# Up chunks of the expert layers on ScalarE's DMA queue, and a gather that reads x in its own order

## The edit

Two things are changed. First, the loads: the helpers that ask for chunks take the engine as an argument, and the two up chunks of blocks 2 to 7 of each layer are asked for by ScalarE, right after it has formed the silu of the block before, and before it copies out its half of the next gathered rows. Gate and down chunks, and all chunks of the first two blocks, stay on SyncE's queue, which skips the others. Second, the gather reads 512 neighbouring values of x for each half. The reordering for the turn is now made by VectorE's copy out of PSUM (the same number of copies in seven blocks of eight, four instead of two in the first of a layer), and both halves of the turn wait for all copies, so that both stand behind the turn of the activations.

```diff
+            place = y_sb[:, HALF * h:HALF * (h + 1)] if q % QUADS else (M[:, 4096:4608], M[:, 512:1024])[h]
+            return place.rearrange("s (k p) -> s k p", k=KD // 2)
+
+        def copies(q):
+
+            return 2 * (q + 1) + 2 * (q // QUADS + 1)
...
+        def load_chunk(eng, l, n):
+
+            if n > PLACES:
+                eng.wait_ge(chunk_used, LAYER_CHUNKS * l + n - PLACES + 1)
+            at = PLACE_ORDER[l][(n - 1) % PLACES]
+            if at == SPLIT_PLACE:
+                load_three(eng, l, n)
+                load_fourth(eng, l, n)
+                return
+            each = PER_QUAD // len(runs[at])
+            for j, run in enumerate(runs[at]):
+                load_run(eng, run, l, n, each * j, each)
+
+        def by_act(n):
+
+            return n >= 2 * CHUNKS and n % CHUNKS in (2, 3)
...
             for n in range(8, LAYER_CHUNKS):
-                load_chunk(0, n)
+                if not by_act(n):
+                    load_chunk(sp, 0, n)
...
             for n in range(8, LAYER_CHUNKS):
-                load_chunk(1, n)
+                if not by_act(n):
+                    load_chunk(sp, 1, n)
...
                 act.activation(silu_sb, PS[:, GU, 0:FE], ACT.Silu).then_inc(silu_ready, 1)
+                for n in (CHUNKS * (i + 1) + 2, CHUNKS * (i + 1) + 3):
+                    if n < LAYER_CHUNKS and by_act(n):
+                        load_chunk(act, l, n)
                 if i + 1 < QUADS:
                     gathered(l, q + 1)
...
-                        ins = pe.matmul(PS[:, GATH[h], :].rearrange("p (k r) -> p k r", k=KD // 2), sel[b][:, t].rearrange("p e s -> p (e s)"),
-                                        xk[:, t, KD // 2 * h:KD // 2 * (h + 1), :], start=(t == 0), stop=(t == TT - 1))
+                        ins = pe.matmul(PS[:, GATH[h], :], sel[b][:, t].rearrange("p e s -> p (e s)"), x[:, t, HALF * h:HALF * (h + 1)],
+                                        start=(t == 0), stop=(t == TT - 1))
                     ins.then_inc(picked_ps, 1)
 
             def turn_gathered(q, h):
 
-                pe.wait_ge(picked_sb, 2 * q + h + 1)
+                pe.wait_ge(picked_sb, copies(q))
                 for k in range(KD // 2):
-                    ins = pe.transpose(PS[:, GATH[h], P * k:P * (k + 1)], picked(q, h)[:, P * k:P * (k + 1)], ident)
+                    ins = pe.transpose(PS[:, GATH[h], P * k:P * (k + 1)], picked(q, h)[:, k, :], ident)
                 ins.then_inc(gath_ps, 1)
...
                 if i + 1 < QUADS:
                     gather(q + 1, 1 - b)
-                    turn_gathered(q + 1, 0)
...
                 ins.then_inc(turn_ps, 1)
                 if i + 1 < QUADS:
-                    turn_gathered(q + 1, 1)
+                    for h in range(2):
+                        turn_gathered(q + 1, h)
...
             def gathered(l, q):
 
+                half = P // 2
                 for h in range(2):
                     dve.wait_ge(picked_ps, 2 * q + h + 1)
-                    dve.tensor_copy(picked(q, h), PS[:, GATH[h], :]).then_inc(picked_sb, 1)
+                    rows = PS[:, GATH[h], :].rearrange("s (p k) -> s k p", k=KD)
+                    if q % QUADS:
+                        both = y_sb.rearrange("s (k p) -> s k p", k=KD)
+                        dve.tensor_copy(both[:, :, half * h:half * (h + 1)], rows).then_inc(picked_sb, 1)
+                    else:
+                        for u in range(2):
+                            dve.tensor_copy(picked(q, u)[:, :, half * h:half * (h + 1)], rows[:, KD // 2 * u:KD // 2 * (u + 1), :])\
+                               .then_inc(picked_sb, 1)
```

More of the change, by code:

```diff
@@ L489, in picked @@
         def picked(q, h):
-            if q % QUADS:
-                return y_sb[:, HALF * h:HALF * (h + 1)]
-            return (M[:, 4096:4608], M[:, 512:1024])[h]
+            place = y_sb[:, HALF * h:HALF * (h + 1)] if q % QUADS else (M[:, 4096:4608], M[:, 512:1024])[h]
+            return place.rearrange("s (k p) -> s k p", k=KD // 2)
+        def copies(q):
+            return 2 * (q + 1) + 2 * (q // QUADS + 1)
         turn = [M[:, 2048 + HALF * b:2048 + HALF * (b + 1)] for b in range(2)]
@@ L535, in build, with chunk_src, last_down, load_run @@
         SMALL_LOADS = 5 + 4 * SUBLAYERS - 2
+        def chunk_src(l, n):
+            i, r = n // CHUNKS, n % CHUNKS
+            four = slice(EXPERTS * l + PER_QUAD * i, EXPERTS * l + PER_QUAD * (i + 1))
+            return (wg_d, wu_d, wd_p)[r // 2][four.start + 2 * (r % 2):four.start + 2 * (r % 2 + 1)]
+        def last_down(l, n):
+            last, h = KF * EXPERTS * (l + 1), n % CHUNKS - 4
+            return wd_d[last - KF * PER_QUAD:last, :, HALF * h:HALF * (h + 1)]
+        def load_run(eng, at, l, n, e, count):
+            ld = chunk(l, n)[1]
+            if n >= LAYER_CHUNKS - 2:
+                eng.dma_start(at.rearrange("p (e n) -> p e n", e=KF * count),
+                             last_down(l, n)[KF * e:KF * (e + count)].rearrange("e p n -> p e n")).then_inc(ld, 16)
+                return
+            src = chunk_src(l, n)
+            if e % 2 == 0 and count % 2 == 0:
+                eng.dma_start(at.rearrange("p (e n) -> p e n", e=count // 2),
+                             src[e // 2:(e + count) // 2].rearrange("e p n -> p e n")).then_inc(ld, 16)
+                return
+            for j in range(0, count, 2):
+                width = D * min(2, count - j)
+                eng.dma_start(at[:, D * j:D * j + width],
+                             src[(e + j) // 2, :, D * (e % 2):D * (e % 2) + width]).then_inc(ld, 16)
+        def load_three(eng, l, n):
+            load_run(eng, M[:, 5120:8192], l, n, 0, 3)
+        def load_fourth(eng, l, n):
+            load_run(eng, gates[:, 0, :], l, n, 3, 1)
+        def load_chunk(eng, l, n):
[5 more added lines that the diff above has]
+                load_fourth(eng, l, n)
+                return
+            each = PER_QUAD // len(runs[at])
[3 more added lines that the diff above has]
+            return n >= 2 * CHUNKS and n % CHUNKS in (2, 3)
         def load_router(eng, l):
@@ L571, in load_piece @@
                 sp.dma_start(dst[e], src).then_inc(ld, 16)
[L573 to L618, removed]
             def dense_loads(l):
@@ L693, in _ @@
             load_ada(DIRECT + 7)
-            load_chunk(0, 4)
+            load_chunk(sp, 0, 4)
             sp.wait_ge(y_ps, 4)
             load_ada(DIRECT + 6)
-            load_chunk(0, 5)
-            load_chunk(0, 6)
+            load_chunk(sp, 0, 5)
+            load_chunk(sp, 0, 6)
             sp.wait_ge(x_ready, 2)
-            load_chunk(0, 7)
+            load_chunk(sp, 0, 7)
             sp.wait_ge(third_ps, LATE_M)
             for n in range(8, LAYER_CHUNKS):
-                load_chunk(0, n)
+                if not by_act(n):
+                    load_chunk(sp, 0, n)
                 if n == PLACES + 1:
@@ L759, in _ @@
             sp.wait_ge(w_lo_ready, 2 * RET_PARTS)
-            load_chunk(1, 1)
+            load_chunk(sp, 1, 1)
             load_part(RAW_PARTS + 2)
@@ L764, in _ @@
             sp.wait_ge(ret_ps, 2 * RET_CHUNKS)
-            load_chunk(1, 2)
+            load_chunk(sp, 1, 2)
             load_part(RAW_PARTS + 4)
             sp.wait_ge(ada_used, sums(BLOCKS))
-            load_chunk(1, 3)
+            load_chunk(sp, 1, 3)
             sp.wait_ge(part_used, halves_used(2 * (RET_PARTS + 3) + 1))
-            load_chunk(1, 4)
+            load_chunk(sp, 1, 4)
             sp.wait_ge(ryT_ps, RH)
-            load_chunk(1, 5)
+            load_chunk(sp, 1, 5)
             sp.wait_ge(w_lo_ready, 2 * (RET_PARTS + 7) - 4)
-            load_three(1, 6)
+            load_three(sp, 1, 6)
             sp.wait_ge(w_lo_ready, 2 * (RET_PARTS + OUT_PARTS) - 4)
@@ L778, in _ @@
             sp.wait_ge(y_ps, 8)
-            load_chunk(1, 7)
+            load_chunk(sp, 1, 7)
             sp.wait_ge(x_ready, 6)
@@ L782, in _ @@
             sp.wait_ge(third_ps, THIRDS)
-            load_fourth(1, 6)
+            load_fourth(sp, 1, 6)
             for n in range(8, LAYER_CHUNKS):
-                load_chunk(1, n)
+                if not by_act(n):
+                    load_chunk(sp, 1, n)
             load_ln(3)
```

## The program it belongs to

```python
def hier_moe(h, rg_w, rg_b, re_w, re_b, w_gate, w_up, w_down):
    ...
    ids = g_idx * EXPERTS_PER_GROUP + e_idx          # 2 of 32 experts for each token
    combine = jnp.einsum('tk,tke->te', w, jax.nn.one_hot(ids, N_EXPERTS, dtype=jnp.float32))

    def expert_step(acc, params):
        wg, wu, wd, cw = params                      # (1024, 256), (1024, 256), (256, 1024)
        y = (jax.nn.silu(hf @ wg) * (hf @ wu)) @ wd
        return acc + cw[:, None] * y.astype(jnp.float32), None
    ...
```

## The kernel as it stood

| what | value |
|---|---|
| time, median of 3 runs | 871.6 us (870.18 to 872.1) |
| the profiled execution's own time | 873.68 us |
| its span | 871.9 us |
| PE (TensorE matmul) busy | 757.5 us, 87% |
| DVE (VectorE) busy | 421.6 us, 48% |
| ACT (ScalarE) busy | 183.9 us, 21% |
| DMA moved | 307.72 MB, mean 353 GB/s |
| queue 1, share of 16 engines' span | 89.3% |
| mean granted TensorE clock | 0.972 |

### Profiler output for the unedited kernel

The page is one execution under the profiler, slowest core; times in us unless marked ns, Lnnn a source line. Parts: engine busy times, 40 slices in busy tenths (PEclk is TensorE's granted clock), DMA queues, the critical chain, the costliest instruction groups (busy, mean ns, idle before and its releaser), DMA issues.

```text
span 871.9 us, 11548 instructions
## 1 busy us (share of the span) xinstructions
PE 757.5 (87%) x4760; PEld 435.6 (50%) x4760; DVE 421.6 (48%) x807; ACT 183.9 (21%) x349; POOL 113.2 (13%) x54
## 2 busy tenths in 40 slices
PE   4798989799999877887979899989879999988883
PEld 1476864444433333333758788868634343433331
DVE  0576976642222202217698877997753221222105
ACT  0126540110000000002315345555121000000000
POOL 0000330002000000404297400000002000000030
PEclk9999999999999999988999999999989999999998
DMA  9999799999999999994866769699867999999993
GB/s 352 393 390 365 268 330 376 419 418 420 419 420 420 421 419 421 419 373 127 309 221 233 249 228 342 250 354 391 355 250 297 403 422 419 421 419 421 420 405 136
DMA packets 73809, 307.72 MB, mean 353 GB/s; under 512 B 9317, under 2 KB 10374, under 8 KB 52634
## 3 DMA queue, kind: packets, MB, share of 16 engines
q1 hardware_dynamic: 71516, 306.72, 89.3%
q10 hardware_dynamic: 2238, 0.24, 0.2%
HBM read 305.89 MB, written 1.05 MB: 352 GB/s over the span
## 4 chain that ended last, share of the span: by engine, by line
PE 47%; DMA 24%; DVE 10%; POOL 6%; SPq 6%; ACT 3%; issue 2%; DVEq 0%; ACTq 0%; POOLq 0%
PE PS L1167 9%; PE PS L1112 9%; DMA W<-in_moe_w_gate 6%; DMA M<-in_moe_w_up 6%; DMA W<-in_moe_w_up 4%; PE PS L1129 4%; PE PS L1202 3%; SPq L593 3%; DMA M<-in_ada_mix_w 3%; PE PS L1456 3%; PE PS L1457 3%; PE PS L1458 3%; PE PS L1503 2%; PE PS L1505 2%; PE PS L1504 2%
## 5 line engine op out<-in xcount | busy, mean ns | idle before, releaser
L1167 PE MATMUL PS<-W,M 128*32 128x256 f32 x1344 | 113.2, 390 | 12.8 <-DMA W<-in_moe_w_up 5.1
L1112 PE MATMUL PS<-x,M 128*128 128x512 f32 x128 | 121.6, 1107 | 0.6 <-DVE M L1748 0.6
L1785 DVE TENSOR_TENSOR M<-M,PS 128x256 f32<-128x256 f32 x16 | 6.7, 421 | 186.6 <-ACT M L838 186.6
L1167 PE MATMUL PS<-M 128*32 128x256 f32 x592 | 86.0, 384 | 7.9 <-DMA W<-in_moe_w_up 4.1
L1167 PEld LDWEIGHTS PS<-W,M 128*32 128x32 f32 x1344 | 64.4, 112 | 46.5 <-issue 28.6
L1536 DVE TENSOR_TENSOR w_lo<-W,w_hi 128x1024 fp32r<-128x1024 f32 x50 | 77.4, 1585 | 8.6 <-ACT w_hi L960 8.6
L1456 PE MATMUL PS<-w_hi,h_hi 128*128 128x512 f32 x176 | 71.2, 404 | 6.0 <-DVE w_lo L1536 6.0
L1457 PE MATMUL PS<-w_lo,h_hi 128*128 128x512 f32 x176 | 69.2, 393 | 0.0
L1764 DVE COPY M<-PS 128x512 f32<-128x512 f32 x32 | 22.1, 691 | 97.2 <-PE PS L1112 97.2
L960 ACT ACTIVATE w_hi<-W 128x1024 fp32r<-128x1024 f32 x50 | 51.7, 1058 | 82.8 <-PE PS L1458 46.8
L1458 PE MATMUL PS<-w_hi,h_lo 128*128 128x512 f32 x176 | 69.0, 392 | 0.0
(11 more groups left out here) (304 smaller groups left out, 1186.5 us busy)
## 6 DMA issues: line engine op xcount, KB each, us to landing
W<-in_moe_w_down SPq DMA_DIRECT2D x19, 2048.0 KB, 27.5
W<-in_moe_w_gate SPq DMA_DIRECT2D x17, 2048.0 KB, 21.8
W<-in_moe_w_up SPq DMA_DIRECT2D x15, 2048.0 KB, 23.4
W<-in_ret_w_in SPq DMA_DIRECT2D x24, 1024.0 KB, 6.0
M<-in_ada_mix_w SPq DMA_DIRECT2D x27, 512.0 KB, 8.4
M<-in_ada_ffn_w SPq DMA_DIRECT2D x24, 512.0 KB, 6.3
M<-in_moe_w_gate SPq DMA_DIRECT2D x12, 1024.0 KB, 23.4
W<-in_ada_ffn_w SPq DMA_DIRECT2D x24, 512.0 KB, 5.4
```

What stands on the lines that cost most here:

```text
L1112: ins = pe.matmul(PS[:, GATH[h], :].rearrange("p (k r) -> p k r", k=KD // 2), sel[b][:, t].rearrange("p e s -> p (e s)"), xk[:, t, KD // 2 ...
L1167: ins = pe.matmul(PS[SLOTS * e:SLOTS * (e + 1), GU, FE * u:FE * (u + 1)], xselT[:, k, SLOTS * e:SLOTS * (e + 1)], w[2 * e + half][:, FE * ...
```

## A guess before measuring

The 16 DMA engines were taken to bound both expert layers at 420 GB/s, with TensorE following. 871.6 - 6 (entry to layer 1) + 2 x 4.5 (layer ends) = 874.6, about 874.5 us, range 865.5 to 883.

## On the chip

Run time went up by 2.8%.

The kernel became slower: 895.43 us (median of 4 runs, 891.62 to 898.26) against 871.85 us, a ratio of 1.0283 (95% interval 1.0255 to 1.0311), some 24 us. The profiled execution has a span of 892.3 us instead of 871.9.

A forecast was written before the change was run, and what follows sets the result against it.

The forecast's parts named there:

- the tails: End of each layer: a gate product and a scatter, 3.6 us each, become exposed; 2 to 8 us per layer, say 4.5.
- The gather: Each of 16 blocks: 3.63 us instead of 7.53; counts only on entry to layer 1, where some 6 us come back.
- The new queue moves no byte faster: Loads in both expert layers: no gain in rate from the second queue, since the DMA engines are already full at 420 GB/s.
- It changes the order: Up chunks are asked for only after the previous block's up product, beside the next gates; cost 4.5 us per layer, at its end.

## Looking back

### Why the prediction was right in its direction and wrong in its size

Forecast was 874.5 us (865.5 to 883), slightly slower; measured were 895.43 us, against 871.85 before. The reason given for the slowdown, a longer end of each layer, holds for layer 0, which lost 7.3 us. The larger part of the loss lies in layer 1, 13.7 us, and came by a path that the sum did not have.

**The main cause of the loss** is that the up chunks were asked for late and out of the order of use. This lengthens the end of both layers, and in layer 1 it starves the DMA engines as well. With the gather changed alone the kernel took 867.61 us; the moved loads on top of it made 895.43. The traces of these two kernels differ by 26.2 us: 7.6 at the end of layer 0, where the last block's gate chunks land late beside its up chunks; 9.2 in layer 1 up to the end of its loads, the engines' starving; 7.9 from there to the last normalization; 1.5 elsewhere. Three more kernels bear this out. With two queues, but the up chunks asked for as early as before the change, the starving was gone and the tails were not: 887.27 us. When in that kernel only the last block's up chunks returned to SyncE's order, the tails went too, and it took 871.61 us. And with one queue, but the up chunks asked for late and behind the down chunks, the kernel took 894.22 us, nearly all of its loss being tails: the last up chunk was the last byte. So the late asking costs time with one queue too, and the second queue costs time even when it is asked early, unless the last block's chunks keep their order.

**The gather: right, a little too large.** It was to cost 3.9 us less per block and to matter only on entry to layer 1. Its eight matmul passes take 3.65 us instead of 7.53, and the change of the gather alone gave 0.5% (ratio 0.995, 0.9931 to 0.9969), about 4 us where 6 were forecast. In the rest of both layers it became waiting, as forecast. Counted from the first gather of layer 1, its loads ended 4.6 us sooner (207.0 after 211.6 us). That first gather gave 2.6 us, less than the 3.9 counted: with the gather alone it took 5.15 us instead of 7.71. The layer starts at a low clock, 0.50 from 640 to 645 us before and 0.66 with the new gather, and there the old gather was hardly slower than its usual 7.53 us, while the new one lost 1.5 us on its 3.65. The Trainium skill, "Advanced Engine Details and Errata", section "Memory Cachelines", says that SBUF reads that step to another 16-byte line for each value pay a penalty. The trace agrees in direction: reading every eighth float32 cost 7.53 us and neighbouring ones 3.65.

**"The new queue moves no byte faster": right.** The rate stayed at 420 GB/s wherever the engines had work, with one queue or two. The Trainium skill, "DMA: Bandwidth & Descriptors", section "Issuing engines are not separate DMA queues", says the same: loads from several engines interleave on the same 16, and only issue time is saved. Here that time was worth nothing: SyncE's issues had taken up to 7.7 us each before, in a stretch at 420 GB/s, and much shorter ones brought no time.

**"It changes the order", and nothing else: the step that failed first.** The sum had no term for the middle of a layer. It supposed that SyncE's queue always held enough to keep the engines full while the up chunks waited to be asked for. But the ring in SBUF has nine places for chunks. While two stand empty, the chunks behind them can run out, since they in turn wait for products that wait for the up chunks. The chain of waits of the changed kernel goes up load, up product, request, up load. Where one lap ends in layer 1 and the next begins:

```profile
712.00:715.00 3.00, 0.00 (x0) 0.00 (x0) 0.00 (x0) 0.00 (x0) 0.00 (x0) 0.50 1.03 430
718.00:721.00 3.00, 3.00 (x36) 1.58 (x32) 0.00 (x0) 0.00 (x0) 0.00 (x0) 0.50 0.47 197
721.00:724.00 3.00, 3.00 (x25) 1.42 (x18) 0.42 (x1) 0.38 (x1) 0.00 (x0) 0.96 0.30 46
```

(Windows of the changed kernel: stretch, busy us and count of TensorE's matmuls and loads, VectorE, ScalarE and GpSimd, clock, DMA share, GB/s.) TensorE waits with nothing to do until 715.85 us, the last load in flight lands, and then the engines have almost nothing, 46 GB/s, until the up product has ended and the next up load has been asked for at 722 us. The five laps of layer 1 took 31.2 us on average against 30 us of transfer per block, the two worst 35.4 and 34.0, and from 700 to 750 us the engines moved 377 GB/s instead of 421. With the request moved back to the old moment the same stretch ran at 420 GB/s.

The late asking in a second queue is not enough for this. Layer 0 of the changed kernel has the same loop, with laps of 27.7 to 30.7 us, and stayed at 420 GB/s. One of the nine places is split over two tiles, and its chunk is asked for in three pieces. Only in layer 1 does an up chunk fall into it, and the two long laps are those. These loads took 27.1 us, the other up loads on that chain 21.5 to 24.9. In the two other kernels that asked late on a second queue the laps with the split place were the longest of layer 1 too (33.6 to 35.7 us, all others of blocks 2 to 6 up to 32.2). With one queue and the late moment the load into that place took 21.7 us, and the engines moved 419 to 421 GB/s in every lap. So the engines ran dry at the end of laps of 33.6 us and more, against 30 us of transfer; laps of up to 32.8 us still ran at 420 GB/s. What makes the split chunk slow beside a second queue was not isolated.

**The clock, not in the sum at all.** The waiting in front of the up product let the granted clock fall to 0.50, the 1.2 GHz level. In the two long laps TensorE had waited 9.5 and 10.8 us for the load. Up products of 64 matmuls that took 3.6 us now took 4.9 to 6.4 us, and they lie on the loop. That is 1.3 to 2.7 us per lap. It does not starve the engines by itself, since in layer 0, at 420 GB/s, these products took 4.9 to 5.3 us as well. How much of the total it makes was not measured by itself.

**The tails: the mechanism right in layer 0, the size off.** At the end of a layer the last block's gate and up chunks were to land together, so that a gate product and a scatter, 3.6 us each, are no longer hidden under the up load. They were put at 4.5 us per layer. In layer 0, where the engines never starved, the last gate chunk landed at 376.7 us, when before the change the last up chunk had, and the next stage began 7.3 us later than before (408.7 after 401.4), inside the 2 to 8 us allowed but above the 4.5 in the sum: the gate product (3.4 us) and the scatter (3.6) came out of hiding whole. With the last block's up chunks alone back in SyncE's order it began at 401.9. In layer 1 the tail was of another kind, which the prediction did not see: the last wait is for the up chunks of block 6, the last block but one, which the late asking and the starved laps had put off, and from the end of that wait (838.1 us) to the last normalization (884.2) lie 46 us of work, where before they were 20 (844.0 to 863.8). Putting the last block's up chunks back in order won nothing there (235.0 us for the layer, after 234.6).

The sum with measured terms, in us of the two profiled spans: 871.9 + 7.3 (layer 0) + 13.7 (layer 1: 234.6 less 220.9) - 0.6 (all else) = 892.3. Forecast were +4.5 and -1.5. The two spans are 20.4 us apart, the medians of the runs 23.6.

What stays open: why the kernel with two queues, the old moment and the last block in order is still about 4 us (871.61 against 867.61 us) above the gather alone (the traces are 2.9 us apart: 0.4 up to the end of layer 0, 1.0 between the expert layers and 1.5 in layer 1), and why the chunk in the split place loads slowly beside a second queue (27.1 us) but not in one (21.7). That the up load shares the engines with SyncE's backlog in the one case, and is served after it in turn in the other, is an argument that no run isolated.

### What to carry to other kernels

When the DMA engines are full, the order of the requests is the schedule: a stream of weights in the order of use, each asked for as soon as its place is free, can lose when a part of it moves to another queue and is asked for at another moment, even where the full rate stays the same. Before a load is issued from an engine that also computes, write down what that engine waits for ahead of the issue. If it is the use of the chunk before, the ring's depth is no help and load, product and request form a loop. Its long laps, and not only their mean, must be compared with the transfer time of a block. And look at the end: of the last block, what lands last should be what is used last.

### What the runs showed of the hardware that was not expected

- Two queues filled at the same time made the chunks needed first land later: the last piece of gate chunks that layer 0 waits for was 37.0 us in flight (339.69 to 376.67 us), and 26.2 us (341.50 to 367.66) with the gather alone. In laps whose up chunk is cut into three pieces, partly with shorter rows, the up load took 27.1 us, otherwise 22.0 to 24.5 in that layer. In the two other kernels with late asking on a second queue these loads took 24.8 to 27.5 us, the others 21.9 to 24.8. That shorter rows win less of the engines is only argued from these laps.
- A wait of TensorE for weights showed the granted clock at 0.50 by its end, and the product behind it took up to 6.35 us instead of 3.66.
- Many of SyncE's issues shrank from 2 to 7 us to about 0.4 us when a part of the loads left its queue, and the kernel gained nothing by it.
- The gather that reads every eighth float32 took hardly longer where its first part ran at a granted clock of 0.50 (7.71 us after 7.53). The one that reads neighbouring values took 5.15 us after 3.65 in a stretch at 0.66.
